# Giving up fourteen TensorE products of ones around the choice of the experts in a hybrid decoder layer

**Profile.** One profiled execution on the slowest core, in us unless ns is written; L12 is line 12 of the kernel. 1 busy time (PEld: TensorE's weight loads), 2 busy tenths in 40 slices (PEclk: granted clock), 3 DMA queues, 4 the chain that ended last, 5 costly groups with the idle time before them and its releaser, 6 DMA issues.

```text
span 764.7 us, 10280 instructions
## 1 busy us (share of the span) xinstructions
PE 725.3 (95%) x4157; PEld 421.3 (55%) x4157; DVE 272.2 (36%) x642; ACT 127.0 (17%) x253; POOL 20.0 (3%) x39
## 2 busy tenths in 40 slices
PE   8999999999999999999999999999898799869994
PEld 7859954488888884644435445345343434343442
DVE  2547399759758213561212112122111111111211
ACT  3433011115223011411111101011011001100110
POOL 1022000110000000000000000000000000000000
PEclk9999999999999999999999999999999799999998
DMA  8972335354332784699999999999999999999995
GB/s 312 387 267 85 109 118 211 111 164 175 111 114 107 315 345 165 241 383 424 429 425 426 424 432 425 426 427 428 425 431 425 426 428 431 423 428 426 428 423 201
DMA packets 38241, 246.31 MB, mean 322 GB/s; under 512 B 4483, under 2 KB 6704, under 8 KB 25522
## 3 DMA queue, kind: packets, MB, share of 16 engines
q1 hardware_dynamic: 35506, 244.94, 78.6%
q10 hardware_dynamic: 2688, 0.69, 0.4%
HBM read 244.58 MB, written 1.05 MB: 321 GB/s over the span
## 4 chain that ended last, share of the span: by engine, by line
PE 72%; DMA 24%; DVE 2%; ACT 1%; issue 1%; POOL 0%; ACTq 0%; SPq 0%; DVEq 0%; POOLq 0%
PE ps L1490 16%; PE ps L1721 15%; DMA ring<-in_w_exp_in_dram 12%; PE ps L1502 9%; DMA arena<-in_w_exp_in_dram 6%; DMA ring<-in_w_exp_out_dram 6%; PE ps L1743 6%; PE ps L1514 5%; PE ps L1791 4%; PE ps L1695 4%; PE ps L1639 4%; PE ps L1763 2%; PE ps L1533 2%; PE ps L1781 1%; DVE arena L1048 1%; PE ps L1448 1%
## 5 line engine op out<-in xcount | busy, mean ns | idle before, releaser
L1490 PE MATMUL ps<-xs_hT,ring 128*128 128x256 f32 x640 | 140.7, 380 | 0.1
L1490 PEld LDWEIGHTS ps<-xs_hT,ring 128*128 128x128 f32 x640 | 120.9, 190 | 17.5 <-issue 1.4
L1721 PE MATMUL ps<-ring,arena 128*64 128x512 f32 x320 | 76.7, 626 | 5.7 <-DMA ring<-in_w_exp_in_dram 5.7
L1502 PE MATMUL ps<-ring,xs_hT 128*128 128x512 f32 x160 | 69.2, 592 | 0.0
L1355 DVE TENSOR_TENSOR arena<-arena,ps 128x256 f32<-128x256 f32 x20 | 12.1, 607 | 139.9 <-ACT arena L790 139.9
L1721 PE MATMUL ps<-arena 128*64 128x512 f32 x256 | 60.4, 615 | 1.1 <-DMA arena<-in_w_exp_in_dram 1.1
L1721 PEld LDWEIGHTS ps<-ring,arena 128*64 128x64 f32 x320 | 22.6, 137 | 52.3 <-issue 50.0
L1502 PEld LDWEIGHTS ps<-ring,xs_hT 128*128 128x128 f32 x160 | 30.2, 190 | 36.9 <-issue 36.8
L1695 PE MATMUL ps<-causal,arena 128*128 128x128 f32 x416 | 49.6, 278 | 0.0
L1695 PEld LDWEIGHTS ps<-causal,arena 128*128 128x128 f32 x416 | 47.9, 193 | 2.5 <-issue 2.5
L1791 PE MATMUL ps<-level_mask,chunk_keep 128*128 128x512 f32 (+1 forms) x104 | 48.1, 605 | 1.0 <-DVE level_mask L1374 1.0
(11 more groups left out here) (265 smaller groups left out, 648.1 us busy)
## 6 DMA issues: line engine op xcount, KB each, us to landing
ring<-in_w_exp_in_dram SPq DMA_DIRECT2D x34, 2048.0 KB, 38.3
arena<-in_w_exp_in_dram SPq DMA_DIRECT2D x24, 2048.0 KB, 39.4
ring<-in_w_exp_out_dram SPq DMA_DIRECT2D x18, 2048.0 KB, 39.5
ring<-in_w_in_dram SPq DMA_DIRECT2D x14, 2048.0 KB, 10.2
arena<-in_w_exp_out_dram SPq DMA_DIRECT2D x8, 2048.0 KB, 39.3
xs_hT<-in_w_exp_out_dram SPq DMA_DIRECT2D x4, 2048.0 KB, 36.6
xs_hT<-in_w_exp_in_dram SPq DMA_DIRECT2D x4, 2048.0 KB, 36.9
ring<-in_w_out_dram SPq DMA_DIRECT2D x2, 2048.0 KB, 7.8
```

Source lines behind the costliest of these rows:

```text
L1490: last = mm(o[:, c * S2:(c + 1) * S2], w[:, k, c * P:(c + 1) * P], hT[:, k, :], start=k == 0, stop=k == KD - 1)
L1502: last = mm(o[:, a * W:(a + 1) * W], hT[:, k, a * P:(a + 1) * P], w[:, k, :], start=k == 0, stop=k == KD - 1)
L1721: last = mm(ps[f * CAP:(f + 1) * CAP, 6 + n % 2, :].rearrange("p (g q b) -> p g q b", g=2, b=2), xg[:, k, at_slot:at_slot + CAP], high_col ...
```

**Starting point.**

- time, median of 3 runs: 767.65 us (767.02 to 768.11)
- profiled execution: its own time, its span: 766.86 us, 764.7 us
- TensorE busy (PE): 725.3 us, 95% of the span
- VectorE busy (DVE): 272.2 us, 36%
- ScalarE busy (ACT): 127.0 us, 17%
- read from HBM: 244.58 MB
- chain that ended last: PE 72%, DMA 24%, DVE 2%, ACT 1%, issue 1%

**Computes.**

```python
def hierarchical_moe(h, w_coarse, b_coarse, w_fine, b_fine, w_exp_in, w_exp_out):
    t = h.reshape(-1, D)
    p_grp = jax.nn.softmax((t @ w_coarse + b_coarse).astype(jnp.float32), axis=-1)
    p_top, grp = lax.top_k(p_grp, 1)
    fine = (t @ w_fine + b_fine).astype(jnp.float32).reshape(-1, N_GROUPS, EXPERTS_PER_GROUP)
    fine_sel = jnp.take_along_axis(fine, grp[:, :, None], axis=1)[:, 0]
    top_logit, local = lax.top_k(fine_sel, EXPERT_TOPK)
    w = jax.nn.softmax(top_logit, axis=-1) * p_top
    expert_id = grp * EXPERTS_PER_GROUP + local
    combine = jnp.sum(jax.nn.one_hot(expert_id, N_EXPERTS, dtype=jnp.float32) * w[..., None], axis=1)
    y = jnp.zeros(t.shape, jnp.float32)
    for e in range(N_EXPERTS):
        gate, up = jnp.split(t @ w_exp_in[e], 2, axis=-1)
        y = y + combine[:, e:e + 1] * ((jax.nn.silu(gate) * up) @ w_exp_out[e]).astype(jnp.float32)
    return y.astype(h.dtype).reshape(B, S, D)
```

**Change tried.** The nine products of ones between the ranks of the first tile and the counts are gone, and so are the five between the ranks of the second tile and the first gather. Nothing else differs; the other calls of `keep_busy` stay.

```diff
             mm(rank_ps(0), before[:], sel[:, 0, :], start=True, stop=True)
-            keep_busy(9, 5)
             mm(count_ps, ones[:], sel[:, 0, :], start=True, stop=False)
             pe.wait_ge(s_sel, 2)
             mm(count_ps, ones[:], sel[:, 1, :], start=False, stop=True).then_inc(s_count_ps, 1)
             mm(rank_ps(1), ones[:], sel[:, 0, :], start=True, stop=False)
             mm(rank_ps(1), before[:], sel[:, 1, :], start=False, stop=True).then_inc(s_rank_ps, 1)
-
-            keep_busy(5, 6)
```

**Estimate beforehand.** Weight loads set the pace in the expert stage. A clock fall costs 1 to 1.5 us, less 0.3 us direct gain, so 0.7 to 1.2 us later; without it, near 767.35 us. Forecast 768.3 us, range 766.7 to 770.4 us.

**Effect.** Change in run time: +0.33%.

The kernel without the fourteen products takes 769.75 us (median of 13 runs, 768.39 to 771.8) against 767.25 us for the kernel before, timed beside it in 13 runs. The ratio is 1.0033, 95% interval 1.0023 to 1.0043: slower by 2.5 us. The profiled execution took 769.99 us with a span of 767.9 us, against 766.86 and 764.7 us.

The account below looks back on a forecast made before the run.

Parts of the forecast that it names:

- the likeliest case: Whole kernel: the clock falls for some 3 us, ending at 768.3 us; within 0.2% of before had chance 0.66.
- the nine products free nothing: First nine products, 2.25 us from 320.45, fill a wait for VectorE; second tile's counts start at 322.99 in any case.
- the clock is what is at stake: Around the choice of experts: TensorE's idle gaps may lower the clock; nearly even, the fall a little likelier.
- TensorE's lateness there reaches the end: First gather and first expert: a shift of the first gather reaches the kernel's end nearly whole.
- one window at 262 GB/s: At 332 us, as the first expert begins: the stream runs thin, 262 GB/s against 442 and 459 later.
- one wait after which the clock had been 0.50: TensorE's idle time of 2.40 us, after which the granted clock was 0.50, 1.2 GHz.
- some 3 us at half speed: Around the first gather: 1 to 1.5 us of work lost, less 0.3 us, so about 0.7 to 1.2 us later.
- a stretch near 540 us: Partly waiting stretch around 540 us, from which 1 to 1.5 us of work lost was taken.
- The case put as the strongest on the other side: Low clock through the 3.6 us gather and first expert's products costs over 2 us; about 769.8 us; slower by over 0.2%: 0.27.
- two gaps close together: Before the first gather: TensorE idle about 2.2 us, 0.9 us of narrow products, idle 0.8 us; makes the fall likelier.
- single gaps of about 2.4 us: Earlier TensorE idle times: after one of 2.40 us the clock was 0.50; after another, around 685 us, 1.00.
- the 0.3 us of direct gain: First gather: the last five products end at 325.04, VectorE has the places at 324.70, so it can start about 0.3 us earlier.

**Why the prediction was right about the cause and short on its size.**

**The main cause.** Without the products TensorE's clock falls from 2.4 to 1.2 GHz while it waits for VectorE, and the first gather then takes 6.63 instead of 3.62 us. The first expert starts 2.9 us later in the trace, the stream of weights stands still for 3 us near 331 us because its next loads wait for that expert, and a stream that runs at 427 GB/s up to the end gives nothing back: 769.75 against 767.25 us. With only the nine products ahead of the counts given up the kernel took 770.56 us, so the whole loss comes from missing those nine; with the gather only made late, by thirteen more products, it took 769.57 us; with the same thirteen put where the stream is full it took 767.5 us, as before.

**How the number stands.** The forecast was 768.3 us against 767.65 us, 0.65 us more and within 0.2% of before. Measured were 2.5 us more, 0.33%, clear of the noise. The time lies inside the range, but the likeliest case did not come.

**Right: the nine products free nothing.** They fill a wait. From the last router product to the counts of the second tile it is 2.58 us before (320.41 to 322.99) and 2.59 us after (319.87 to 322.46).

**Right: the clock is what is at stake, and TensorE's lateness there reaches the end.** Both were argued from one window at 262 GB/s and one wait after which the clock had been 0.50. Thirteen more products of ones show the second: the same 2.9 us of work cost 2.4 us ahead of the first gather and nothing that can be measured ahead of the fifth.

**Mis-sized: how long the low clock lasts.** The likeliest case took some 3 us at half speed, 0.7 to 1.2 us of delay, and a time of 768.3 us, within 0.2% of before. The clock was low for 10.2 us, from 320.6 to 330.9. The chain from the last router product to the first expert is 8.25 us before and 11.71 us after: 0.43 us more for the counts, the ranks and the step to the gather, and 3.01 us more for the gather. The expert starts only 2.9 us later in the trace since the router ended 0.54 us earlier in that execution. The 3 us were read from a stretch near 540 us and carried over, but the low clock has no fixed length: 3.4 us with the five products alone out, 6.8 us with the nine alone out, 10.2 us with all out, in the executions profiled. The case put as the strongest on the other side, a low clock through the whole gather and the first expert's products and about 769.8 us, is the one that came, but for the first expert, which ran at the full clock. The range up to 770.4 us held it; a time slower by over 0.2% had been given a chance of 0.27.

**Wrong: why the clock would fall.** It was put down to two gaps close together, and weighed against single gaps of about 2.4 us, one followed by a fall and one not. But the clock fell 0.3 us after the last product, before either gap could count as long, and it fell with the first gap alone when only the nine were given up. In one execution with all fourteen and thirteen more ahead of the first gather it fell at 320.2 us with no gap at all. That the fall was called is thus in part luck. The products ahead of it were narrow in each of these, 36 and 32 columns; whether those are the reason wasn't tried.

**Swallowed and too large: the 0.3 us of direct gain.** Giving up the last five products was to let the gather start when VectorE has written the 0/1 places that it reads, 0.3 us before those products end. They did end 0.3 us behind the places. But the counts and ranks at the low clock took 1.5 us up to VectorE's step (322.46 to 323.98), where before they ended 0.86 us after their start (322.99 to 323.85), so the places came no sooner. With only the five out, where these ran at the full clock, the gather did start 1.85 us after the counts (322.50 to 324.35) instead of 2.06 us in the chain, and then took 5.44 us. That is 0.2 us and not 0.3, as there is a step of 0.14 us between the places and the gather. Even that may be too much: the first record of the gather before stands at 324.88 us, 1.89 us after the counts, while the five products are still ending.

**What to carry to other kernels.**

Products that do nothing are worth their place if they keep TensorE's clock up through a wait, and if a stretch on the critical path follows the wait; judge them by the granted clock behind the wait, and take away one group at a time. In a kernel that streams weights, look for the stretch in which the DMA share falls below 1: there TensorE's lateness turned into lost time at nearly one to one (2.9 us of products cost 2.4 us), while where the share stayed at 1 the same 2.9 us were free. Do not carry the length of a low-clock stretch from one place of a trace to another.

**What the hardware showed that was not expected.**

The clock fell 0.3 us into a gap, and in one execution while TensorE worked without a stop: with thirteen more products behind them, the nine products ran at 0.50 (windows 321:322 and 322:323 us, PE busy 1.00). The program up to there is that of the kernel before, in whose profiled execution the same stretch shows 1.00. Two more profiles in which the nine products stay show 1.00 there as well, so in this stretch it is one fall in four. Whether and when the clock falls is thus not fixed by the program alone; in the four profiles with a fall it comes between 320.2 and 324.9 us. The Trainium skill, page "TensorE: Matmul & The Clock Gate", section "What's actually happening", says that the window in which the chip judges how busy TensorE has been runs free of the kernel, and that the point at which the clock changes therefore moves. The 1.00 and the 0.50 in the same stretch of the two executions fit that, but no run here shows that it is the reason. What does not show here is by how much the time of the kernel before, 765.49 to 770.07 us in 31 runs, is spread by this: each kernel was profiled once, and the mean granted clock alone doesn't tell a long run (0.989 in the one of 770.07 us, 0.982 in one of 767.42 us).
